# Two norm scale vectors multiplied into the rows of an output projection's weight, in a hybrid GLA and S5 decoder layer

### What does this kernel compute?

```python
h = rms_norm(x, g_pre_mix)
q, k, v, g, gk_lr, u = jnp.split(h @ w_in, cuts, axis=-1)
...
o_gla = rms_norm(o_gla, gla_norm).reshape(bsz, length, D_GLA)      # 4 heads of 128, one gla_norm of 128
o_gla = (o_gla * jax.nn.silu(g.astype(f32))).astype(x.dtype)
...
y5 = jax.nn.gelu(y5)
y5 = y5 * jax.nn.sigmoid(y5 @ w_s5_glu.astype(f32))
y5 = rms_norm(y5, s5_norm).astype(x.dtype)                         # one s5_norm of 512

mix = jnp.concatenate([o_gla, y5], axis=-1) @ w_o                  # w_o is 1024 x 1024
x = x + rms_norm(mix, g_post_mix)
h = rms_norm(x, g_pre_ffn)
f = (jax.nn.silu(h @ w_gate) * (h @ w_up)) @ w_down
x = x + rms_norm(f, g_post_ffn)
```

### Which lines change?

The loads of `wo` go from GpSimd's queue, where they came from HBM as f32 and were written as bf16, to ScalarE's queue in the first round of the pipeline. Each brings 128 rows of `w_o` as f32 into one buffer, `wos`; ScalarE multiplies them by the scale vector, writes `wo` in bf16, and then issues the next load. The products on VectorE lose the vector: the GLA product becomes a product of two tensors, and the S5 norm's four products of one channel tile each become one over all four, with `tB` read again for each.

```diff
+                  ("wgk_sb", [256], F32), ("gkT", [BT], F32), ("wos", [D], F32)])
...
+    wos = r4["wos"]
...
-    def pipeline(FRONT, MIDG, MIDS, BACK, NORM=None, TAIL=None, START=None):
+    def pipeline(FRONT, MIDG, MIDS, BACK, NORM=None, TAIL=None, START=None, WO=None):
...
             gl += norm(i + 2)
+            if WO and i == 0:
+                gl.append(WO())
...
-        for k in range(8):
-            h = 2 * (k % 2) + k // 2 if k < 4 else k
-            g.dma_start(out=wo[:, k, :], in_=w_o[h * 128:(h + 1) * 128, :]).then_inc(*T.up("dma_wo", ("wo",), by=16))
...
-        pipeline(FRONT, MIDG, MIDS, BACK, NORM, TAIL)
+        def WO():
+            def load(k):
+                h = 2 * (k % 2) + k // 2 if k < 4 else k
+                a.dma_start(out=wos, in_=w_o[h * 128:(h + 1) * 128, :]).then_inc(*T.up("dma_wo", ("wos", k), by=16))
+            yield 8
+            a.wait_ge(*T.at("gcol"))
+            load(0)
+            for k in range(8):
+                yield (10, 16, 20, 22, 25, 29, 34, 40)[k]
+                a.wait_ge(*T.at("wos", k))
+                seq("act_tables", a.mul(wo[:, k, :], wos, glan if k < 4 else s5n[:, k - 4:k - 3]), ("wo",))
+                if k < 7:
+                    load(k + 1)
+
+        pipeline(FRONT, MIDG, MIDS, BACK, NORM, TAIL, WO=WO)
...
-            stt(mixg[b.par][:, :, 0:nt], bank("o", "o", b.idx).rearrange("p (g t) -> p g t", g=4)[:, :, 0:nt], glan,
-                rs.rearrange("p a b c -> p (a b) c")[:, :, 0:nt], ALU.mult, ALU.mult).then_inc(
+            tt(mixg[b.par][:, :, 0:nt], bank("o", "o", b.idx).rearrange("p (g t) -> p g t", g=4)[:, :, 0:nt],
+                rs.rearrange("p a b c -> p (a b) c")[:, :, 0:nt], ALU.mult).then_inc(
...
-            for ft in range(4):
-                stt(mixs[:, ft, 0:nt], gv[:, ft, 0:nt], s5n[:, ft:ft + 1], tB[:, 0:nt], ALU.mult, ALU.mult).then_inc(
-                    *T.up("dve_back", ("mixs", b.idx)))
+            tt(mixs[:, :, 0:nt], gv[:, :, 0:nt], tB[:, 0:nt].unsqueeze(1).to_broadcast([128, 4, nt]), ALU.mult).then_inc(
+                *T.up("dve_back", ("mixs", b.idx)))
```

More of the change, by code:

```diff
@@ L243, in build_once @@
                   ("mixg0", [4, BT], BF16), ("mixg1_h0", [2, 16, NSEQ], F32), ("Sg", [4, 2, 128], F32),
-                  ("wgk_sb", [256], F32), ("gkT", [BT], F32)])
+                  ("wgk_sb", [256], F32), ("gkT", [BT], F32), ("wos", [D], F32)])
     wds = [r3["wdA"], r4["wdB"]]
```

### Where does the old version spend its time?

How to read it: one execution, slowest core, us unless ns; L and a number is a source line. 1 busy time by engine, 2 the same in 40 slices (tenths; PEclk the granted TensorE clock), 3 DMA queues, 4 the chain that set the end, 5 groups by cost and what they waited for, 6 DMA issues and landing times.

```text
span 1045.5 us, 18643 instructions; the slowest of 8 cores (1025.6 to 1045.5 us)
## 1 busy us (share of the span) xinstructions
PE 868.5 (83%) x6752; PEld 488.5 (47%) x6752; DVE 542.2 (52%) x865; ACT 477.9 (46%) x828; POOL 106.9 (10%) x158
## 2 busy tenths in 40 slices
PE   0156477898987979885789899999999999999986
PEld 0145365665655555552434344444444444444474
DVE  6976878988877878887223312331133212321131
ACT  4546357767575756645433721542135321411131
POOL 7502211111111101100004000000000000000000
PEclk9998599999988989896889999999999999999999
DMA  8864363653726363467724923300231003100220
GB/s 263 173 163 97 122 126 73 133 139 60 171 56 144 80 132 69 101 170 247 237 106 99 213 37 121 121 1 1 75 107 61 1 1 121 61 1 1 81 81 22
DMA packets 43196, 106.40 MB, mean 102 GB/s; under 512 B 5057, under 2 KB 18514, under 8 KB 41954
## 3 DMA queue, kind: packets, MB, share of 16 engines
q1 hardware_dynamic: 28994, 85.28, 25.2%
q0 software_dynamic: 14112, 19.93, 14.2%
HBM read 102.42 MB, written 34.23 MB: 131 GB/s over the span
## 4 chain that ended last, share of the span: by engine, by line
PE 62%; DVE 17%; ACT 9%; issue 7%; DMA 4%; DVEq 0%; ACTq 0%; SPq 0%
PE bankA L901 13%; PE bankV L901 13%; PE pairW L954 8%; PE pairO L954 7%; PE bankA L646 5%; DMA x1r<-x_scratch 3%; PE pairO L888 2%; PE bankA L659 2%; PE bankV L646 2%; DVE tp L1556 2%; DVE X L1569 1%; DVE X L1560 1%; PE pairW L868 1%; PE pairW L888 1%; PE pairW L858 1%
## 5 line engine op out<-in xcount | busy, mean ns | idle before, releaser
L1650 DVE TENSOR_TENSOR actT<-sgt,bankV 128x512 bf16<-128x512 f32 (+1 forms) x110 | 66.2, 607 | 219.8 <-PE bankV L901 177.7
L1231 ACT ACTIVATE sgt<-bankA 128x512 f32<-128x512 f32 (+1 forms) x110 | 57.6, 533 | 168.3 <-PE bankA L901 155.3
L901 PE MATMUL bankA<-h2T,wgA 128*128 128x512 bf16 (+1 forms) x440 | 92.2, 354 | 6.9 <-ACT sgt L1231 6.9
L901 PE MATMUL bankA<-h2T,wgB 128*128 128x512 bf16 (+1 forms) x440 | 90.6, 349 | 3.6 <-ACT sgt L1231 3.6
L901 PE MATMUL bankV<-h2T,wuA 128*128 128x512 bf16 (+1 forms) x440 | 91.8, 353 | 0.8 <-DVE actT L1650 0.8
L901 PE MATMUL bankV<-h2T,wuB 128*128 128x512 bf16 (+1 forms) x440 | 90.8, 350 | 0.0
L646 PE MATMUL bankA<-hT,win 128*128 128x256 bf16 (+3 forms) x648 | 81.3, 286 | 9.1 <-ACT vb L1043 6.8
L646 PEld LDWEIGHTS bankA<-hT,win 128*128 128x128 bf16 (+1 forms) x648 | 64.0, 105 | 21.3 <-issue 11.2
L901 PEld LDWEIGHTS bankA<-h2T,wgA 128*128 128x128 bf16 x440 | 40.4, 100 | 49.0 <-issue 9.7
L901 PEld LDWEIGHTS bankV<-h2T,wuA 128*128 128x128 bf16 x440 | 40.8, 100 | 43.6 <-issue 2.9
L901 PEld LDWEIGHTS bankV<-h2T,wuB 128*128 128x128 bf16 x440 | 40.1, 99 | 42.5 <-issue 1.8
(11 more groups left out here) (295 smaller groups left out, 1544.6 us busy)
## 6 DMA issues: line engine op xcount, KB each, us to landing
x_scratch<-xf SPq DMA_DIRECT2D x17, 512.0 KB, 3.7
x1r<-x_scratch SPq DMA_DIRECT2D x17, 512.0 KB, 5.5
x1o<-x_scratch SPq DMA_DIRECT2D x17, 512.0 KB, 4.4
wst<-w_in SPq DMA_DIRECT2D x8, 1032.0 KB, 8.9
xt<-xp SPq DMA_DIRECT2D x16, 512.0 KB, 6.2
xf<-xp SPq DMA_DIRECT2D x16, 512.0 KB, 11.3
yp<-ot SPq DMA_DIRECT2D x16, 512.0 KB, 2.9
wg_bf<-w_gate POOLq DMA_DIRECT2D x32, 176.0 KB, 4.4
```

The source lines that it names most:

```text
L901: ins = mm(bk[:, 0:ng], lhsT=wt[half][:, kt, c0:c0 + 128], rhs=h2T[:, kt, 0:ng], start=kt == 0, stop=kt == 7)
L1231: actv(sgt[ff % 2][:, 0:ng], bank("a", "gate", gi, ff)[:, 0:ng], AF.Silu).then_inc(*T.up("act_ffn", ("free", "gate", gi, ff), ("sgt", gi, ...
L1650: tt(actT[:, ff, 0:ng], sgt[ff % 2][:, 0:ng], bank("v", "up", gi, ff)[:, 0:ng], ALU.mult).then_inc(*T.up("dve_ffn", ("free", "up", gi, ff) ...
```

### How fast was the old version?

| | |
|---|---|
| Busy, whole span | PE 868.5 us (83%), DVE 542.2 (52%), ACT 477.9 (46%), POOL 106.9 (10%) |
| Busy from 150 to 200 us | PE 41.70 of 50 us, DVE 44.64, ACT 36.14 |
| Busy from 60 to 110 us | PE 32.49 of 50 us, DVE 34.19, ACT 25.20, DMA share 0.44 |
| Busy from 110 to 150 us | PE 26.34 of 40 us, DVE 29.97, ACT 17.01, DMA share 0.63 |
| Chain that ended last | PE 62%, DVE 17%, ACT 9%, issue 7%, DMA 4% |
| Loads of `wo`, issued by POOL at 40.5 to 44.1 us | 8, each 256 KB as written, 10.9 us to landing (median) |
| Loads of 512 KB from HBM to `xt` | 16, 6.2 us to landing (median) |
| First projection of block 0 (L888) | 165.9 us |

### What was predicted before the run?

The prediction had VectorE and TensorE taking turns on the path at 150 to 500 us. From 1043.6 us it took 3.4 us for VectorE's products and added 2 us for block 0's waits: 1042.2 us, range 1037 to 1048.5.

### Faster or slower?

Change in run time: +0.97%.

The changed kernel took 1053.86 us (median), the kernel before 1043.28 us beside it: a ratio of 1.0097, with a 95% interval of 1.0081 to 1.0113. It is about 10 us slower. The profiled execution has a span of 1051.7 us on its slowest core, core 1; the cores lie between 1037.1 and 1051.7 us.

The account below looks back on a forecast made before the run.

Parts of the forecast that it names:

- what the loads take in all: Block 0, ScalarE: eight load-and-product steps through one buffer, 7.35 us each, take 59 us, about as long as the block.
- The gap takes most of it ... I leave 2 us: Block 0: ScalarE's 17.44 us gap absorbs most waiting; the last two waits delay V copies about 5 us; 2 us cost.
- what TensorE hides: Soon after the V copies in block 0: TensorE's 3.43 us lost to "issue" may hide part of the delay.
- the gain on VectorE: Eight prompt blocks: four S5 products become one, saving 0.43 us per block, 3.4 us in all; GLA product given nothing.
- The rival: Block 0: loads land in 6 to 8 us, nothing hidden, V copies and block 8 us late: 1048 us; slower 0.29.

### Why was the prediction wrong?

The prediction was 1042.2 us in a range to 1048.5, a small gain; the change came to 1053.86 us against 1043.28.

**The main cause.** ScalarE runs its program in order, and the change puts eight waits for loads into its program in block 0. With one buffer, each load starts only after the product before it. While ScalarE stands in a wait, the work behind it is late: the first copy of V, which TensorE needs before it goes on, came at 142.0 us where it was at 131.4, and the first output projection at 177.6 us where it was at 167.7 (medians of the cores). These 9.9 us match the loss of about 10 us. With the weight loaded during setup and the same eight products in the same places, the kernel took 1.0008 of the time before, interval 0.9984 to 1.0032, against 1.0097 for the change: the waits are the loss, and the products cost little. The loads and ScalarE's products without the change on VectorE cost as much as the whole change (1.0102).

**Right in its sum: what the loads take in all.** The forecast had 59 us for eight loads and products one after another. On the slowest core the first load is issued at 88.32 us and the last product ends at 148.5: 60 us. That the sum agrees so well is in part luck: a load took 4.9 us to land (median) and not 6.2, but the largest took 9.8, and other work ran in between.

**The step that failed: "The gap takes most of it ... I leave 2 us".** ScalarE had one long idle gap in block 0, 17.44 us. The forecast set the sum of the waits against it, gave the copies of V a delay of about 5 us, and left 2 us of cost for the kernel. The loads and products on ScalarE alone cost about 10 us. The gap did take waits, but only for ScalarE's own work behind it, and only waits that stand ahead of it. On the slowest cores of the two executions the first copy of V came 13.57 us later, in two parts:

- 4.09 us were there at the end of the gap. Five waits come ahead of it (8.14, 4.47, 0.28, 4.00 and 0.25 us). With the five products they brought ScalarE to the gap 18.55 us late, and 2.97 us of the gap were left. But work between these waits and the gap came late for other engines. The first two waits moved the casts of the GLA state from 96.19 to 106.40 us, and with them GpSimd's product on that state from 99.77 to 110.00. VectorE's additions that need it came at 117.28 us where they had been at 113.20, and ScalarE's first step behind the gap waits, through TensorE, for these additions. What this costs in the end is not settled: two kernels that kept the first six waits, but not the last two ahead of the copies of V, lie at 1.0018 and 1.0043, the one without any wait for a load in block 0 at 1.0008, and their intervals overlap.
- 9.48 us came behind the gap, where ScalarE had no idle time before and the copies of V are next. The wait for the seventh load held it idle for 6.05 us, and two of the products with their issues took the rest. TensorE then waited 11.04 us for V. With the last two products placed behind the copies of V and all loads kept, the kernel took 1.0018 of the time before (0.9990 to 1.0046). With these two tiles loaded in setup it took 1.0043 (1.0018 to 1.0067). So by the middle values the last two waits make more than half of the loss.

The forecast put the delay of the V copies at "about 5 us"; it was 10.7 us in the median and 13.6 between the slowest cores.

**Half right: what TensorE hides.** In the kernel before, TensorE lost 3.43 us on the slowest core soon after the copies of V to "issue", a time in which it waited for nothing that the profile shows; the forecast let it hide part of a delay. It did: on the eight cores this gap was 2.4 to 5.1 us before, and with the change no such gap was over 1.4 us. With the waits for loads gone from block 0 the copy of V was 2.6 us late, the gap was at most 1.8 us, and no delay was left in the first projection (166.9 against 167.7 us). But with the change the delay shrank only from 10.7 to 9.9 us (medians) between the copy of V and the first projection. What took the gain back in part was the start behind the long wait: TensorE had stood idle for 8 to 11 us, its granted clock was 0.51 in the next 4 us on the slowest core (the lower level, 1.2 GHz), and 32 matmuls took 5.55 us there and not 3.65.

**Mis-sized: the gain on VectorE.** The forecast took 3.4 us from eight blocks, "nearly all on the path": 0.43 us per block from making four S5 products one. In the last block, where GpSimd is idle, it measured 0.45 us (1.67 to 1.22). Beside GpSimd's product the four took 2.61 us and the one takes 2.23, 0.38 us less, in five blocks, and in two blocks almost nothing went. The GLA product, for which the forecast had nothing, fell from 1.29 to 1.225 us. In all VectorE saved 2.8 us in the eight blocks. But with the VectorE products alone, the time fell to 0.9987 of before (0.9966 to 1.0007): 1.4 us. How much of the 2.8 us reaches the end of the slowest core is therefore open; the interval holds all of it and none.

**The rival.** The case that was named for slower had the right mechanism (the waits push the V copies and the block) and 8 us for it, where the first projection came 9.9 us late. Its reason was not quite what happened: it had loads of 6 to 8 us and nothing hidden, and the loads took 4.9 us (median) and the gap did hide some. Its 1048 us was still too low, and it had the smaller chance, 0.29 for slower.

### What carries over to other kernels?

An idle gap on an in-order engine takes up only the waits ahead of it, and not for the work between the wait and the gap that other engines need. A wait behind the gap gets nothing from it. So do not set the sum of the waits against the sum of the idle time, but go through the slots one by one and ask what stands right behind each wait and who needs it. A load into a single buffer costs what is left of its landing time when its slot comes (6.05 of 9.53 us for the seventh), so place the product behind the work that others wait for, or load ahead. When work is taken off an engine, ask whether the saving is as large at the end as it is on that engine: 2.8 us over eight blocks here gave 1.4 us, and that not beyond doubt.

### What did the runs show of the hardware?

Delaying GpSimd's product on the state had a side that I had not expected: VectorE got faster. Rows of VectorE and then of GpSimd, kernel before (start us, us):

```profile
98.43 7.11 DVE L1569 TENSOR_TENSOR_SCAN X<-RTs,X 128x848 f32<-128x848 f32 x2
105.64 4.22 DVE L1585 TENSOR_TENSOR mixg_h<-X,CT 128x256 f32<-128x256 f32 x2
...
113.20 1.28 DVE L1518 TENSOR_TENSOR S<-S,bankV 128x512 f32<-128x512 f32 x2 [0.24 <-DVE c L1579]
...
99.77 9.17 POOL L413 TENSOR_TENSOR S<-S,ebl 128x2048 f32<-128x2048 f32 x2 [3.89 <-ACT S0b L1141]
```

And of the changed kernel, where GpSimd's product comes later and finds VectorE idle:

```profile
98.44 3.95 DVE L1583 TENSOR_TENSOR_SCAN X<-RTs,X 128x848 f32<-128x848 f32 x2
102.50 1.12 DVE L1599 TENSOR_TENSOR mixg_h<-X,CT 128x256 f32<-128x256 f32 x2
...
117.28 1.28 DVE L1532 TENSOR_TENSOR S<-S,bankV 128x512 f32<-128x512 f32 x2 [10.56 <-POOL S L413]
...
110.00 7.18 POOL L413 TENSOR_TENSOR S<-S,ebl 128x2048 f32<-128x2048 f32 x2 [14.15 <-ACT S0b L1141]
```

Apart, the scans and products of VectorE take 5.07 us and not 11.33, and GpSimd's two 7.18 and not 9.17. GpSimd's work came 10.2 us late, and VectorE's additions to the state only 4.1 us. About 2 us of the difference is what GpSimd's products took less. The other 4.2 us are time that had lain between GpSimd's end (108.94 us) and these additions (113.20 us) in the kernel before, because VectorE itself was busy until then. What VectorE gained went into its wait of 10.56 us. The Trainium skill, SBUF — State Buffer, section "Who interferes with whom", says that a VectorE instruction with two SBUF inputs contends with a GpSimd instruction that reads SBUF, and that the port pair which the two engines share is an exclusive lock. The traces agree: these scans and products have two inputs in SBUF, and the S5 product, also with two, ends 1.08 us after GpSimd's product, though it starts 1.15 us before GpSimd's end (258.83 against 257.85 + 2.13 us) and takes 1.22 us where GpSimd is idle.
